# Masked neighbourhood biases made once in the first feed-forward block and read back from DRAM

## The edit

The unmasked bias of all eight pairs of branch B (four in each of the two layers) is loaded during the feed-forward block of layer 0, one every third unit, masked by GpSimd there, and stored in a new DRAM tensor of 4 MB. In attention a pair of B is loaded from that tensor in one transfer, and VectorE waits for the transfer alone.

```diff
+MASK_AT = [6 + 3 * j for j in range(DEPTH * BLK + 1)]
...
+        masked = nc.dram_tensor("masked", [DEPTH * BLK, P, 2 * TILES * S], F32, kind="Internal").ap()
...
         def n_bias(l, s):
-            per = {BC: 2, BB: 2, BA: 1}
-            return l * (16 * sum(per[q // 4] for q in range(s % 2, PAIRS, 2))) + 16 * sum(per[q // 4] for q in range(s % 2, s + 1, 2))
+            per = {BC: 2, BB: 1, BA: 1}
+            return 16 * DEPTH * BLK + l * (16 * sum(per[q // 4] for q in range(s % 2, PAIRS, 2))) + 16 * sum(per[q // 4] for q in range(s % 2, s + 1, 2))
...
+            def load_unmasked(j):
+
+                l, blk, ring = j // BLK, j % BLK, j % 2
+                if j >= 2:
+                    sp.wait_ge(masked_stored, 16 * (j - 1))
+                for half in range(2):
+                    row = (half * B_HEADS + 2 * blk) * RPB_ROWS
+                    src = bass.AP(rpb.tensor, row * RPB_PITCH, [[2 * B_HEADS * RPB_ROWS * RPB_PITCH, DEPTH], [1, GRID_W],
+                                                                [RPB_PITCH, 2 * RPB_ROWS], [1, GRID_W]])
+                    sp.dma_start(bias[64 * half:64 * half + 64, ring, :, :, :].rearrange("p m t (r c) -> p (m t r) c", c=GRID_W),
+                                  src[l]).then_inc(bias_landed[ring], 16)
+
+            def store_masked(j):
+
+                sp.wait_ge(bias_masked, j + 1)
+                sp.dma_start(masked[j, :, :], bias[:, j % 2, :, :, :].rearrange("p m t k -> p (m t k)")).then_inc(masked_stored, 16)
+
             def load_bias(l, s):
 
                 b, blk, ring = s // 4, s % 4, s % 2
                 if b == BB:
-                    for half in range(2):
-                        row = (half * B_HEADS + 2 * blk) * RPB_ROWS
-                        src = bass.AP(rpb.tensor, row * RPB_PITCH, [[2 * B_HEADS * RPB_ROWS * RPB_PITCH, DEPTH], [1, GRID_W],
-                                                                    [RPB_PITCH, 2 * RPB_ROWS], [1, GRID_W]])
-                        sp.dma_start(bias[64 * half:64 * half + 64, ring, :, :, :].rearrange("p m t (r c) -> p (m t r) c", c=GRID_W),
-                                      src[l]).then_inc(bias_landed[ring], 16)
+                    sp.dma_start(bias[:, ring, :, :, :].rearrange("p m t k -> p (m t k)"), masked[l * BLK + blk, :, :]).then_inc(bias_landed[ring], 16)
                     return
...
                 for u in range(2 if l == 0 else 1, U_MIX - 2):
                     load(l, u)
+                    if l == 0 and u in MASK_AT:
+                        j = MASK_AT.index(u)
+                        if j >= 1:
+                            store_masked(j - 1)
+                        if j < DEPTH * BLK:
+                            load_unmasked(j)
 
                 sp.wait_ge(t5_stored, 16)
+                sp.wait_ge(masked_stored, 16 * DEPTH * BLK)
                 load_bias(l, 0)
...
             for l in range(DEPTH):
                 inverse_rms(l, 0)
+                if l == 0:
+                    pool.wait_ge(mask_landed, 16)
+                    for j in range(DEPTH * BLK):
+                        pool.wait_ge(bias_landed[j % 2], 32 * (j // 2 + 1))
+                        tiles = bias[:, j % 2, :, :, :].rearrange("p m t k -> p (m t) k")
+                        every = bass.AP(mask[:, :].tensor, mask[:, :].offset, [list(mask[:, :].ap[0]), [0, 2 * TILES], [1, S]])
+                        pool.tensor_tensor(tiles, tiles, every, ALU.add).then_inc(bias_masked, 1)
                 inverse_rms(l, 1)
...
-                for s in range(4 * BB, 4 * BB + 4):
-                    pool.wait_ge(bias_landed[s % 2], n_bias(l, s))
-                    tiles = bias[:, s % 2, :, :, :].rearrange("p m t k -> p (m t) k")
-                    every = bass.AP(mask[:, :].tensor, mask[:, :].offset, [list(mask[:, :].ap[0]), [0, 2 * TILES], [1, S]])
-                    pool.tensor_tensor(tiles, tiles, every, ALU.add).then_inc(bias_masked, 1)
...
                 def add_bias(s):
                     b, ring = s // 4, s % 2
-                    if b == BB:
-                        dve.wait_ge(bias_masked, l * 4 + (s - 4 * BB + 1))
-                    else:
-                        dve.wait_ge(bias_landed[ring], n_bias(l, s))
+                    dve.wait_ge(bias_landed[ring], n_bias(l, s))
```

More of the change, by code:

```diff
@@ L173, in build @@
         bias_landed = [sem(f"bias_landed{i}") for i in range(2)]
+        masked_stored = sem("masked_stored")
         half_done, unit_used, quarter_turned, h_turned, scores_ready, probs_turned, pv_done, o_turned, t5_product, y_done, row_product = map(
@@ L348, in _ @@
                 pool.tensor_scalar(subln, subln, 1.0 - lam_init(l), None, ALU.mult).then_inc(setup_done, 1)
-            pool.wait_ge(mask_landed, 16)
             def inverse_rms(l, j):
```

## The program it belongs to

```python
for l in range(DEPTH):                                    # DEPTH = 2
    x = x + 0.5 * swiglu(rmsnorm(x, g_ff1[l]), w1_ff1[l], w3_ff1[l], w2_ff1[l])
    h = rmsnorm(x, g_mix[l])
    p = h @ w_in[l]
    ...
    o_a = diff_attention(...)                             # 4 heads
    o_b = neighborhood_attention(bq, bk, bv, na_rpb[l])   # 8 heads, branch B
    o_c = dilated_attention(...)                          # 8 heads
    g = jax.nn.sigmoid(gates)
    merged = g[:, :, 0] * (o_a @ w_br_a[l]) + g[:, :, 1] * (o_b @ w_br_b[l]) + g[:, :, 2] * (o_c @ w_br_c[l])
    x = x + merged @ w_o[l]
    x = x + 0.5 * swiglu(rmsnorm(x, g_ff2[l]), w1_ff2[l], w3_ff2[l], w2_ff2[l])
return rmsnorm(x, g_final)

def neighborhood_attention(q, k, v, rpb):     # a query sees 16 columns of a 64-wide grid, and all 4 rows
    ...
    bias = rpb[:, rel_r[:, None, None], rel_c[None]]
    s = einsum('bhqd,bhrqcd->bhqrc', qrow, knb) + bias
    pr = softmax(s)
```

## The kernel as it stood

| what | value |
|---|---|
| time, median of three | 1308.63 us |
| profiled execution: its own time, its span | 1309.32 us, 1307.2 us |
| busy, whole span: PE / DVE / ACT / POOL | 98% / 60% / 48% / 3% |
| busy from 350 to 390 us: PE / DVE | 37.67 us / 39.27 us |
| busy from 60 to 160 us: PE / DVE / POOL | 100.00 us / 50.09 us / 0.00 us |
| TensorE waits for `probs` of VectorE (L1176), all | 3.7 us, 4 times, longest 1.7 us |
| mask adds on POOL (L369), layer 0: start and length | 347.43 (3.51), 353.11 (2.41), 358.28 (3.77), 369.92 (2.39) us |
| mask adds, all eight: shortest, median, longest | 2.391, 2.416, 3.766 us |
| raw weight load to landing, 60 to 250 us | 4.6, 4.7, 5.1 us (min, median, max) |
| raw weight load to landing, 330 to 400 us | 4.7, 4.9, 10.6 us |
| bias load of branch B, 256 KB each, 16 of them | 5.4 us |
| DMA, whole span | 236.74 MB, 21056 packets under 512 B |

### Profiler output for the unedited kernel

How to read it: one execution, slowest core, us unless ns; L and a number is a source line. 1 busy time by engine, 2 the same in 40 slices (tenths; PEclk the granted TensorE clock), 3 DMA queues, 4 the chain that set the end, 5 groups by cost and what they waited for, 6 DMA issues and landing times.

```text
span 1307.2 us, 16743 instructions
## 1 busy us (share of the span) xinstructions
PE 1286.8 (98%) x6707; PEld 1086.6 (83%) x6707; DVE 789.7 (60%) x1012; ACT 623.5 (48%) x747; POOL 41.5 (3%) x53
## 2 busy tenths in 40 slices
PE   6999999999999999999999999999999999999998
PEld 4888888999878888888888888899988888888886
DVE  4545556555998865555475444564479887654454
ACT  5344445334766454444454444444367663544443
POOL 2000000000210000000000000000003000000000
PEclk8999999999999999999999999999999999999999
DMA  6555555564744545555545555455648445555551
GB/s 243 188 181 182 188 193 178 179 223 177 194 128 154 186 161 202 187 190 193 192 164 191 193 193 189 164 194 189 198 162 226 129 162 185 185 193 193 183 181 54
DMA packets 56619, 236.74 MB, mean 181 GB/s; under 512 B 21056, under 2 KB 27456, under 8 KB 29688
## 3 DMA queue, kind: packets, MB, share of 16 engines
q1 hardware_dynamic: 55568, 234.70, 52.3%
q10 hardware_dynamic: 968, 1.31, 0.3%
q0 software_dynamic: 32, 0.02, 0.0%
HBM read 234.94 MB, written 1.07 MB: 181 GB/s over the span
## 4 chain that ended last, share of the span: by engine, by line
PE 91%; DVE 5%; issue 1%; POOL 1%; ACT 1%; DMA 0%; SPq 0%; POOLq 0%; DVEq 0%; ACTq 0%
PE bank L589 29%; PE bank L591 29%; PE bank L590 29%; DVE wlo L910 1%; PE bank L650 1%; DVE probs L1176 1%; PE bank L627 1%; PE bank L797 1%; DVE pTl L1130 1%; PE bank L811 1%; DMA raw<-in_stream 0%; DVE hTl_last L1028 0%; DVE sneg L1103 0%; ACT whi L394 0%; DVE hTl L1133 0%
## 5 line engine op out<-in xcount | busy, mean ns | idle before, releaser
L910 DVE TENSOR_TENSOR wlo<-raw,whi 128x2048 fp32r<-128x2048 f32 x210 | 480.9, 2291 | 297.1 <-ACT whi L394 297.0
L394 ACT ACTIVATE whi<-raw 128x2048 fp32r<-128x2048 f32 x210 | 400.8, 1910 | 258.0 <-PE bank L591 257.8
L589 PE MATMUL bank<-whi,xTh 128*128 128x512 f32 x1088 | 433.1, 398 | 8.4 <-DVE h L953 6.7
L591 PE MATMUL bank<-whi,xTl 128*128 128x512 f32 x1088 | 426.1, 392 | 0.0
L590 PE MATMUL bank<-wlo,xTh 128*128 128x512 f32 x1088 | 425.3, 391 | 0.0
L589 PEld LDWEIGHTS bank<-whi,xTh 128*128 128x128 f32 x1088 | 205.4, 189 | 51.0 <-issue 8.0
L591 PEld LDWEIGHTS bank<-whi,xTl 128*128 128x128 f32 x1088 | 205.0, 188 | 44.1
L590 PEld LDWEIGHTS bank<-wlo,xTh 128*128 128x128 f32 x1088 | 205.5, 189 | 40.2
L589 PE MATMUL bank<-whi,hTh 128*128 128x512 f32 x320 | 124.9, 390 | 0.0
L591 PE MATMUL bank<-whi,hTl 128*128 128x512 f32 x320 | 124.6, 389 | 0.0
L590 PE MATMUL bank<-wlo,hTh 128*128 128x512 f32 x320 | 124.5, 389 | 0.0
(11 more groups left out here) (138 smaller groups left out, 1116.6 us busy)
## 6 DMA issues: line engine op xcount, KB each, us to landing
raw<-in_stream SPq DMA_DIRECT2D x210, 1024.0 KB, 4.8
bias<-t_rows SPq DMA_DIRECT2D x24, 256.0 KB, 6.5
bias<-in_rpb SPq DMA_DIRECT2D x16, 256.0 KB, 5.4
raw<-in_stream SPq DMA_DIRECT2D x8, 256.0 KB, 6.5
x<-in_x SPq DMA_DIRECT2D x4, 256.0 KB, 5.3
gate<-in_g_final ACTq DMA_DIRECT2D x1, 512.0 KB, 3.4
out_y<-nat SPq DMA_DIRECT2D x1, 512.0 KB, 2.7
gate<-in_lam ACTq DMA_DIRECT2D x1, 256.0 KB, 7.5
```

What stands on the lines that cost most here:

```text
L394: act.activation(whi[:, s, :], raw[:, s, :], ACT.Copy).then_inc(hi_ready, 1)
L589: pe.matmul(dst, sh, mh, start=start, stop=False)
L591: return pe.matmul(dst, sl, mh, start=False, stop=stop)
L910: dve.tensor_tensor(wlo[:, s, :], raw[:, s, :], whi[:, s, :].bitcast(F32), ALU.subtract).then_inc(unit_split, 1)
```

## On the chip

The kernel needs nearly the same time, 0.35% less.

The kernel after takes 1304.17 us (median of six, 1303.08 to 1305.22) against 1308.72 us before in the same comparison (median of six, 1307.54 to 1309.89). The ratio is 0.9965 with a 95% interval of [0.9953, 0.9977], so it is faster by 0.35%, or 4.55 us (by the interval, 3.0 to 6.2 us). The profiled execution has a span of 1302.1 us; before it was 1307.2 us.

A forecast was written before the change was run, and what follows sets the result against it. TensorE, 98% busy, was taken to bound the kernel. 1308.6 us less 4.8 us lost in attention plus 0.2 us for the added work gave 1304.0 us, between 1302.4 and 1306.8 us, with chance 0.78 for faster.

The forecast's parts named there:

- The price of one add: Attention, VectorE beside GpSimd's mask adds: four scalings take 3.05 us against 1.14 us, 1.9 us per add, about 8 us a layer.
- What reaches the end: Attention, TensorE's probability transposes: six units take 56.2 and 55.2 us against 53.3 us undisturbed; the 4.8 us loss goes completely.
- What the loads cost: Attention, bias read back: one transfer in large rows replaces two in small pieces, part of why the 4.8 us goes.
- What is added: First feed-forward block: eight adds, 4 MB stored and 4 MB loaded cost 0 to 1 us; weight loads have 12.5 us.
- the forecast danger: First feed-forward block: store and bias load delay weight loads beyond 12.5 us, 10.4 us added, about 1314 us; slower 0.06.
- Why the adds do no harm there: First feed-forward block: VectorE idles half of that time and GpSimd all of it, so the added work should fit.

## Review

### Why the prediction was right

**The main cause.** Eight adds of GpSimd (128 x 1024, 2.4 us each) ran in attention beside VectorE, and each held VectorE instructions that read and write SBUF alone. VectorE was busy for 39.3 us of 40 there, so TensorE came to wait for the scaled probabilities. With the adds shortened to 8 columns of 256 (the rest of the mask left out) and all loads and waits kept, the kernel before took 1303.0 us in place of 1308.12 us; with full adds put back into the kernel after it took 1308.54 us, the time of before. Taking the adds away gives the gain and putting them back takes it, so the adds in attention are the cause of the 4.5 us.

**The price of one add.** Said: four scalings take 3.05 us beside an add and 1.14 us without, 1.9 us a piece. After the change they take 1.14 us, and with the adds back 3.07 us again. Of the eight adds of the kernel before, seven held VectorE by 1.9 to 2.2 us each and one, at 994.02 us, by 1.1 us: 8.2 us in layer 0 and 7.2 us in layer 1, against the "about 8 us a layer" that was said. Also said: a VectorE instruction that runs beside an add is held. That was too wide. It depends on which of the two started first and on what the instruction reads. By the Trainium skill, "SBUF — State Buffer", section "Who interferes with whom", GpSimd shares a pair of SBUF ports with VectorE, the lock is exclusive and lasts for a whole instruction, and whichever comes first has it; a VectorE instruction with two SBUF inputs, or a `tensor_scalar` in a two-port mode, takes part in that. The trace agrees: a subtraction that started 0.08 us after an add took 2.88 us in place of 0.68 us, and an add that started 0.75 us after a `wlo` subtraction took 3.77 us in place of 2.4 us.

**What reaches the end.** Said: of about 8 us that VectorE loses in each layer only 2.9 + 1.9 = 4.8 us reach TensorE. That was read from the time between TensorE's transposes of the probabilities, one group to each 1 MB unit of weights (56.2 and 55.2 us for six units, 53.3 us undisturbed). After the change six units take 53.45 and 53.46 us, so the profile gives 2.76 + 1.77 = 4.5 us, and the medians differ by 4.55 us (1308.72 to 1304.17). The term was 0.3 us too large, since the six units are not all exactly 8.89 us: the first takes 9.03 us. That the forecast of 1304.0 us lies within 0.2 us of the measured 1304.17 us is in part luck, as the median of the kernel before itself was 1308.72 us in one set of runs and 1308.12 us in another. The matmul waits of TensorE for the probabilities alone, 3.7 us, would have given too little.

**What the loads cost.** Said: the loss should go completely, in part because one large transfer takes the place of two in small pieces. That part of the reason did not hold. With the large transfer alone and the adds kept (a bias landed in 4.4 us in place of 5.4 us, its values left out) the kernel took 1307.95 us against 1308.12 us, ratio 1.000 [0.9991, 1.001]. Each bias had been there in time already: the profile of the kernel before lists no wait of VectorE for an add or a bias load.

**What is added.** Said: 0 to 1 us for the work in the first feed-forward block, since a weight load has 12.5 us to land. With that work left out (and with it the bias and mask of branch B) the kernel took 1303.3 us, a ratio of 0.9966 to the kernel before where the whole change has 0.9965, each uncertain by about 1.6 us; the cost can't be told from zero. TensorE was busy for 100.00 us from 60 to 160 us, before and after, and had no wait from 35 to 200 us. Weight loads landed in 5.8 us (median) and 7.3 us (worst) from 60 to 190 us, where they had taken 4.7 and 5.1 us before, so 5 us of room were left, and the forecast danger, loads later than 12.5 us, did not come near. The DMA share of 0.81 in that stretch was still not a limit.

**Why the adds do no harm there.** The prediction argued this from idle time alone. The trace of the kernel after says more. Its timeline of GpSimd, 30 to 220 us:

```profile
40.77 2.40 POOL L389 TENSOR_TENSOR bias<-bias,mask 128x1024 f32<-128x1024 f32 x1 [11.47 <-DMA bias<-in_rpb]
59.56 3.82 POOL L389 TENSOR_TENSOR bias<-bias,mask 128x1024 f32<-128x1024 f32 x1 [16.39 <-DMA bias<-in_rpb]
```

Its timeline of VectorE, 36 to 66 us:

```profile
42.03 3.29 DVE L934 TENSOR_TENSOR wlo<-raw,whi 128x2048 fp32r<-128x2048 f32 x1 [1.11 <-ACT whi L418]
...
58.83 2.29 DVE L934 TENSOR_TENSOR wlo<-raw,whi 128x2048 fp32r<-128x2048 f32 x1 [1.12 <-ACT whi L418]
```

The seven adds from 59.56 us on take 3.6 to 3.95 us. The one at 59.56 us started while VectorE was at `wlo`, so GpSimd waited and VectorE did not; it then ran to 63.38 us beside two gatings (`h`, one input in PSUM) that kept their 0.48 us. Every `wlo` that starts from 58.8 to 165 us kept 2.29 us. The first add, at 40.77 us, came ahead of a `wlo` instead: it kept its 2.40 us, and the `wlo` of 42.03 us took 3.29 us, so VectorE was held by 1.0 us. TensorE did not feel it: it was busy for all 25.00 us from 35 to 60 us. So two things make the adds harmless in this block. The order in time spares VectorE seven times out of eight, and where it does not, VectorE has idle time to make up for it (50 us in 100). An add that holds a `wlo` for its full 2.4 us does not occur in this trace.

### What to carry to other kernels

An engine with 3% of the span, off the path of the limiting engine, can still cost time through an engine beside it. Look for instructions of another engine that take longer beside it than elsewhere (here 3.05 against 1.14 us), and do so in the stage where that other engine is full. Work that doesn't depend on the data is well moved to a stage where the engine it collides with idles, even at the price of 8 MB more traffic, if the transfers it delays have room. The size of the gain is read from the beat of the limiting engine, undisturbed against disturbed, not from the sum of what was held (about 15 us here, of which 4.5 us counted).

### What the runs showed of the hardware

- The length of a held instruction in the trace includes its waiting: the adds of 2.4 us show 3.77 us beside `wlo` in attention before, and 3.6 to 3.95 us in the feed-forward block after, so GpSimd's busy time rose from 41.5 to 48.2 us although it made eight adds of the same size.
- VectorE instructions with one input in PSUM were not held. In the kernel after, the gating `h` kept 0.48 us at 62.39 us beside the add that ran to 63.38 us. In the kernel before, beside the add from 994.02 to 996.44 us, two subtractions with an input in PSUM (`pTl`, 993.99 us) kept their 1.28 us together, and the next one, with both inputs in SBUF (`hTl`, 995.18 us), took 1.53 us in place of 0.42 us.
- In the block that loads and stores the biases, 248 GB/s were moved for 100 us beside a TensorE that was busy for all of it, and weight loads of 1 MB came 1.1 us later (median) than at 188 GB/s.
